# Conditioning weights laid out transposed in a hybrid decoder layer: each shift and scale column as one sum along the free axis

### What does this kernel compute?

```python
mod = einsum('bd,de->be', silu(c), w_ada) + b_ada        # c (8,1024), w_ada (1024, 3*1024)
shift, scale, gate = split(mod, 3)
h = rms_norm(x, norm_pre) * (1 + scale) + shift          # x (8, 2048, 1024)
xa, ga, q, k, v, gb = split(h @ w_in)                    # six parts of 512 columns
ya = rms_norm(rg_lru(conv4(xa)) * silu(ga))              # recurrent half
yb = rms_norm(dilated_attention(rotary(q), rotary(k), v) * silu(gb))   # 3 patterns, 8 heads
x = x + gate * rms_norm(concat(ya, yb) @ w_out, norm_post)
```

### What was edited?

`w_ada` comes in three pieces: shift and scale transposed (`w_adaT`: 16 pieces of 128 columns x 1024, scale and shift in turn), and the gate part apart. c comes as a row too, is spread over the partitions by two matmuls (`spread_c`) and goes through Silu into `SCR`. Each column of shift or scale is then one VectorE multiplication with a sum along the free axis. The first four blocks of x are fetched ahead of the conditioning weights, the later ones wait for the q weights; the angle arithmetic runs ahead of the sums, the masks behind the first convolution; ScalarE modulates all eight parts of the first `hT`, one by one as their columns come, and the first projection takes them one by one. The table `wbd` is half as wide. `FILL` stays as it is.

```diff
 # host
-w_ada
+w_adaT = np.stack([w_ada2[:, D:2 * D].T.reshape(8, 128, D), w_ada2[:, 0:D].T.reshape(8, 128, D)], axis=1).reshape(2 * D, D)
+w_adag = w_ada2[:, 2 * D:]
-wbd = np.zeros((128, 2, 4, 128), np.float32)
+wbd = np.zeros((128, 2, 4, 64), np.float32)
 # SyncE
+            sp.dma_start(out=c_row, in_=crow_d).then_inc(sem("ld_crow"), 16)
+            sp.dma_start(out=posi, in_=pos_d).then_inc(sem("ld_pos"), 16)
             sp.dma_start(out=pp, in_=pp_d).then_inc(sem("ld_pp"), 16)
...
-            ld_ada(0)
-            sp.dma_start(out=posi, in_=pos_d).then_inc(sem("ld_pos"), 16)
-            ld_x(0)
+            for t in range(4):
+                ld_x(t)
+            for n in range(16):
+                ld_ada(n)
+            sp.dma_start(out=wbd.rearrange("p g m -> p (g m)"), in_=wbd_d).then_inc(sem("ld_wbd"), 16)
             sp.dma_start(out=mask32, in_=mask_d).then_inc(sem("ld_mask"), 16)
-            for t in range(1, 4):
-                ld_ada(t)
-                ld_x(t)
-            for t in range(4, 8):
-                ld_ada(t)
-            sp.dma_start(out=wbd.rearrange("p g m -> p (g m)"), in_=wbd_d).then_inc(sem("ld_wbd"), 16)
+            sp.wait_ge(sem("ld_wq"), 16)
             for t in range(4, NB):
                 ld_x(t)
 # GpSimd
-            pool.wait_ge(sem("ld_wada4"), 16)
+            pool.wait_ge(sem("ld_wada10"), 16)
             load_x(0, 0)
             load_x(1, 0)
-            pool.wait_ge(sem("ld_wada6"), 16)
+            pool.wait_ge(sem("ld_wada13"), 16)
             load_w("v")
             load_w("q")
 # TensorE
-            def ada_columns():
-                pe.wait_ge(sem("v_acc"), 8)
-                for i in range(16):
-                    ins = pe.matmul(bank(5, i, i + 1), lhsT=acc[:, i * 128:(i + 1) * 128], rhs=ones32[:, 0:1], start=True, stop=True)
+            def spread_c():
+                pe.wait_ge(sem("ld_crow"), 16)
+                for h in range(2):
+                    ins = pe.matmul(bank(2 + h), lhsT=ones32[0:1, :], rhs=c_row[:, h * 512:(h + 1) * 512], start=True, stop=True)
...
                 for kc in range(8):
+                    if s == 0 and g == 0:
+                        pe.wait_ge(sem("a_hT"), kc + 1)
                     ins = pe.matmul(o, lhsT=WX[g][:, cj, kc, :], rhs=hT[:, kc, tc * 512:(tc + 1) * 512], start=(kc == 0), stop=(kc == 7))
 # ScalarE
+            act.wait_ge(sem("t_crow"), 1)
+            act.activation(out=SCR, in_=ps[:, 1024:2048], func=AF.Silu).then_inc(sem("a_scr"), 1)
+            act.wait_ge(sem("v_ang"), 9)
+            act.activation(out=SN, in_=ANG, func=AF.Sin).then_inc(sem("a_sin"), 1)
...
-            hT_even(0, (0, 2))
+            for kc in range(8):
+                p, kk = kc // 2, kc % 2
+                act.wait_ge(sem("t_xT"), p + 1)
+                act.wait_ge(sem("v_mod"), 2 * kc + 2)
+                act.activation(out=hT[:, kc, 0:512], in_=bank16(tr_bank(("x", 0, p)))[:, kk * 512:(kk + 1) * 512],
+                               func=AF.Identity, scale=smc(SM_G1 + kc), bias=smc(SM_SHIFT + kc)).then_inc(sem("a_hT"), 1)
 # VectorE
-            for kc in range(3):
-                ada_sum(kc)
-            ada_sum(3)
-            x_norm(0)
-            for kc in range(4, 8):
-                ada_sum(kc)
...
+            def ada_sum(n):
+                dve.wait_ge(sem("ld_wada%d" % n), 16)
+                if n == 0:
+                    dve.wait_ge(sem("a_scr"), 1)
+                dve.scalar_tensor_tensor(out=wadaT[n], in0=wadaT[n], scalar=1.0, in1=SCR, op0=ALU.mult, op1=ALU.mult,
+                                         accum_out=smc(SM_RAW + n)).then_inc(sem("v_acc"), 1)
+            def ada_column(n):
+                kc = n // 2
+                dve.wait_ge(sem("v_acc"), n + 1)
+                if n % 2 == 0:
+                    dve.tensor_scalar(out=smc(SM_G1 + kc), in0=smc(SM_RAW + n), scalar1=ppc(PP_NPRE + kc), scalar2=smc(SM_B1 + kc),
+                                      op0=ALU.mult, op1=ALU.add).then_inc(sem("v_mod"), 1)
+                else:
+                    dve.tensor_tensor(out=smc(SM_SHIFT + kc), in0=smc(SM_RAW + n), in1=ppc(PP_BSH + kc), op=ALU.add).then_inc(sem("v_mod"), 1)
...
             wrap(5)
-            dve.wait_ge(sem("t_modc"), 1)
...
-            hT_odd(0, (1, 3))
+            ada_sum(0)
+            x_norm(0)
+            for n in range(1, 16):
+                ada_sum(n)
+                ada_column(n - 1)
+            ada_column(15)
...
-                if s < NS:
-                    conv(s)
+                conv(s)
+                if s == 0:
+                    trig_end()
```

More of the change, by code:

```diff
@@ L37 @@
 SM_SC, SM_G1, SM_SHIFT, SM_C4, SM_N4, SM_N8, SM_SS, SM_STD, SM_RSTD = 0, 8, 16, 24, 28, 32, 36, 52, 68
-SM_CARRY, SM_ONE, SM_SSP, SM_STDP, SM_RSTDP, SM_POSF, SM_SP, SM_HB, SM_LNH = 84, 88, 96, 112, 128, 144, 160, 164, 172
+SM_CARRY, SM_ONE, SM_SSP, SM_STDP, SM_RSTDP, SM_POSF, SM_SP, SM_HB, SM_LNH, SM_B1, SM_RAW = 84, 88, 96, 112, 128, 144, 160, 164, 172, 173, 181
 FILL = [[("q", 2 * s), ("v", 2 * s), ("q", 2 * s + 1), ("v", 2 * s + 1)] for s in range(6)]
@@ L67, in build_program @@
     pos_d = nc.dram_tensor("pos", [128, NB], I32, kind="ExternalInput").ap()
-    wada_d = nc.dram_tensor("w_ada", [D, 3 * D], F32, kind="ExternalInput").ap()
+    wadaT_d = nc.dram_tensor("w_adaT", [2 * D, D], F32, kind="ExternalInput").ap()
+    wadag_d = nc.dram_tensor("w_adag", [D, D], F32, kind="ExternalInput").ap()
+    crow_d = nc.dram_tensor("c_row", [1, D], F32, kind="ExternalInput").ap()
     rows_d = nc.dram_tensor("rows", [1, 4 * D], F32, kind="ExternalInput").ap()
@@ L72, in build_program @@
     wout_d = nc.dram_tensor("w_out", [D, D], F32, kind="ExternalInput").ap()
-    wbd_d = nc.dram_tensor("wbd", [128, 8 * 128], F32, kind="ExternalInput").ap()
+    wbd_d = nc.dram_tensor("wbd", [128, 8 * 64], F32, kind="ExternalInput").ap()
     mask_d = nc.dram_tensor("maskT", [128, 256], F32, kind="ExternalInput").ap()
@@ L113, in build_program @@
         o_small = alloc(208)
-        o_wbd = alloc(1024)
+        o_wbd = alloc(512)
         yT = b16v(o_yT, 8 * S).rearrange("p (e t) -> p e t", e=8)
@@ L123, in build_program @@
         sm = f32v(o_small, 208)
-        wbd = f32v(o_wbd, 1024).rearrange("p (g m) -> p g m", g=8)
+        wbd = f32v(o_wbd, 512).rearrange("p (g m) -> p g m", g=8)
         def smc(c0, n=1):
@@ L175, in tanh_a @@
             return RR[s % 2] if s < NS - 2 else (T1, T2)[s % 2]
-        o_wada = [o_QT, o_QT + 2048, o_V, o_V + 2048, o_LT, o_LT + 2048, o_LT + 4096, o_KT + 2048]
-        wada_sl = [f32v(o, 2048) for o in o_wada]
-        acc = f32v(o_R, 2048)
+        wadaT = [f32v(o + i * D, D) for o, n in ((o_LT, 6), (o_KT + 2048, 2), (o_QT, 4), (o_V, 4)) for i in range(n)]
+        SCR = f32v(o_R, D)
+        c_row = f32v(o_R + D, D, 0, 1)
         xs = [f32v(o_sgb + s * D, D) for s in range(4)]
@@ L272, in transpose_read @@
             if u[0] == "x":
-                return [("v_hT" if u[2] % 2 else "a_hT", 4 * u[1] + 2 * (u[2] // 2) + 2)]
+                if u[1] == 0:
+                    return [("a_hT", 2 * u[2] + 2)]
+                return [("v_hT", 4 * u[1] + 2 * (u[2] // 2) - 2) if u[2] % 2 else ("a_hT", 4 * u[1] + 2 * (u[2] // 2) + 6)]
             if u[0] == "gn":
@@ L334, in _, with ld_ada @@
         def _(sp):
+            sp.dma_start(out=c_row, in_=crow_d).then_inc(sem("ld_crow"), 16)
+            sp.dma_start(out=posi, in_=pos_d).then_inc(sem("ld_pos"), 16)
             sp.dma_start(out=pp, in_=pp_d).then_inc(sem("ld_pp"), 16)
-            def ld_ada(kc):
-                sp.dma_start(out=wada_sl[kc], in_=wada_d[kc * 128:(kc + 1) * 128, 0:2 * D]).then_inc(sem("ld_wada%d" % kc), 16)
+            def ld_ada(n):
+                sp.dma_start(out=wadaT[n], in_=wadaT_d[n * 128:(n + 1) * 128, :]).then_inc(sem("ld_wada%d" % n), 16)
             def ld_x(blk):
@@ L361, in _ @@
                     sp.wait_ge(sem("v_accg"), kc - 1)
-                sp.dma_start(out=wg_sl[kc % 2], in_=wada_d[kc * 128:(kc + 1) * 128, 2 * D:3 * D]).then_inc(sem("ld_wg%d" % (kc % 2)), 16)
+                sp.dma_start(out=wg_sl[kc % 2], in_=wadag_d[kc * 128:(kc + 1) * 128, :]).then_inc(sem("ld_wg%d" % (kc % 2)), 16)
             for i in range(2):
@@ L420, in _ @@
             pool.memset(ones64, 1.0).then_inc(c, 1)
-            pool.wait_ge(sem("ld_wada4"), 16)
+            pool.wait_ge(sem("ld_wada10"), 16)
             load_x(0, 0)
             load_x(1, 0)
-            pool.wait_ge(sem("ld_wada6"), 16)
+            pool.wait_ge(sem("ld_wada13"), 16)
             load_w("v")
             load_w("q")
[L428 to L432, removed]
+            load_x(0, 1)
+            load_x(1, 1)
+            load_x(0, 2)
+            load_x(1, 2)
+            load_x(0, 3)
+            load_x(1, 3)
+            pool.wait_ge(sem("v_acc"), 16)
             for cj in range(4):
@@ L495, in x_transpose @@
                 ins.then_inc(sem("t_xT"), 1)
-            def ada_columns():
```

(74 more changed lines are left out.)

### What does the profiler show before the change?

The page is one execution under the profiler, slowest core; times in us unless marked ns, Lnnn a source line. Parts: engine busy times, 40 slices in busy tenths (PEclk is TensorE's granted clock), DMA queues, the critical chain, the costliest instruction groups (busy, mean ns, idle before and its releaser), DMA issues.

```text
span 502.9 us, 10453 instructions; the slowest of 8 cores (499.2 to 502.9 us)
## 1 busy us (share of the span) xinstructions
PE 387.4 (77%) x3596; PEld 198.7 (40%) x3596; DVE 370.9 (74%) x513; ACT 354.6 (71%) x558; POOL 59.0 (12%) x76
## 2 busy tenths in 40 slices
PE   0024689959858995989979768778978888997994
PEld 0024334424323442334434323445555665543441
DVE  1586748486686878898889855689688897577776
ACT  3110578977978987586877797987778998755552
POOL 1022000000000010000000000024244544500000
PEclk9999999969979999799999999766789999998999
DMA  8999955050020256022180004400460000466796
GB/s 231 335 324 210 210 100 153 0 167 2 1 83 2 72 104 119 1 84 52 34 206 5 2 0 177 160 2 3 75 96 3 3 5 1 128 207 209 284 299 214
DMA packets 15779, 54.86 MB, mean 109 GB/s; under 512 B 1648, under 2 KB 3824, under 8 KB 14064
## 3 DMA queue, kind: packets, MB, share of 16 engines
q1 hardware_dynamic: 12960, 45.81, 29.1%
q0 software_dynamic: 2768, 8.39, 10.1%
HBM read 52.10 MB, written 10.49 MB: 124 GB/s over the span
## 4 chain that ended last, share of the span: by engine, by line
PE 32%; ACT 21%; DVE 19%; issue 13%; DMA 11%; SPq 1%; POOL 1%; DVEq 1%; ACTq 0%; POOLq 0%
DMA big<-x 11%; PE ps L700 9%; PE ps L536 6%; PE ps L517 4%; ACT big L900 4%; PE ps L657 3%; DVE big L1203 3%; PE ps L531 3%; DVE big L1109 3%; PE ps L628 2%; ACT L784 2%; DVE big L1139 2%; ACT big L720 2%; ACT big L784 1%; DVE big L1141 1%
## 5 line engine op out<-in xcount | busy, mean ns | idle before, releaser
L536 PE MATMUL ps<-big 128*128 128x512 bf16 x384 | 92.6, 392 | 8.8 <-DVE big L1141 8.8
L900 ACT ACTIVATE big<-ps 128x1024 bf16<-128x1024 f32 x76 | 75.0, 1028 | 10.1 <-PE ps L628 9.9
L1203 DVE TENSOR_TENSOR big<-big 128x1024 bf16<-128x1024 bf16 x76 | 63.2, 867 | 16.6 <-ACT big L900 16.4
L517 PE MATMUL ps<-big 128*128 128x512 bf16 x256 | 64.7, 408 | 8.1 <-ACT big L734 4.3
L657 PE MATMUL ps<-big 128*64 128x128 bf16 (+2 forms) x1136 | 59.1, 245 | 12.2 <-DVE big L1203 9.8
L700 PE MATMUL ps<-big 128*128 128x512 bf16 x256 | 57.6, 387 | 3.5 <-DVE big L1260 3.5
L536 PEld LDWEIGHTS ps<-big 128*128 128x128 bf16 x384 | 37.5, 100 | 55.2 <-issue 17.4
L628 PE MATMUL ps<-big 64*128 64x32 bf16 (+1 forms) x984 | 45.5, 225 | 7.8 <-ACT big L900 5.9
L517 PEld LDWEIGHTS ps<-big 128*128 128x128 bf16 x256 | 25.0, 103 | 52.6 <-issue 30.1
L628 PEld LDWEIGHTS ps<-big 64*128 64x128 bf16 x984 | 33.0, 137 | 30.7 <-issue 30.7
L493 PE MATMUL ps<-big 128*128 128x128 bf16 x128 | 11.9, 269 | 39.8 <-DVE big L1005 38.0
(11 more groups left out here) (120 smaller groups left out, 636.8 us busy)
## 6 DMA issues: line engine op xcount, KB each, us to landing
big<-x SPq DMA_DIRECT2D x32, 512.0 KB, 6.0
big<-w_ada SPq DMA_DIRECT2D x8, 1024.0 KB, 18.9
out<-big SPq DMA_DIRECT2D x15, 512.0 KB, 3.1
big<-w_att POOLq DMA_DIRECT2D x4, 1024.0 KB, 14.2
big<-w_ada SPq DMA_DIRECT2D x8, 512.0 KB, 4.7
big<-vscr SPq DMA_DIRECT2D x2, 2048.0 KB, 9.8
big<-w_lru POOLq DMA_DIRECT2D x8, 256.0 KB, 29.2
vscr<-big SPq DMA_DIRECT2D x1, 2048.0 KB, 13.4
```

Source lines behind the costliest of these rows:

```text
L517: ins = pe.matmul(o, lhsT=WX[g][:, cj, kc, :], rhs=hT[:, kc, tc * 512:(tc + 1) * 512], start=(kc == 0), stop=(kc == 7))
L536: ins = pe.matmul(o, lhsT=hT[:, kc, i * 128:(i + 1) * 128], rhs=W_[:, kc, :], start=(kc == 0), stop=(kc == 7))
L900: act.activation(out=Pt[pt], in_=view(ps[:, sb_ * 512:sb_ * 512 + 1], [[512, 2], [1, 512]]), func=AF.Exp, scale=0.125).then_inc(sem("a_e"), 1)
L1203: dve.tensor_tensor(out=pv, in0=pv, in1=mview, op=ALU.mult).then_inc(sem("v_p"), 1)
```

### How fast was the old version?

| | before |
|---|---|
| time, median of 3 runs | 505.07 us (503.06 to 505.88) |
| profiled execution, its own time | 504.4 us |
| its span on the slowest core | 502.9 us |
| PE / DVE / ACT / POOL busy | 77% / 74% / 71% / 12% |
| mean granted TensorE clock, per core | 0.909 to 0.930 |
| DMA moved | 54.86 MB |

### What happened to the run time?

Change in run time: +1.2%.

| | before | after |
|---|---|---|
| time, median | 504.93 us (503.06 to 505.88, 4 runs) | 510.67 us (509.83 to 511.02, 4 runs) |
| ratio to before, 95% interval | | 1.0116 [1.0084, 1.0147] |
| spans of the eight cores, profiled execution | 499.2 to 502.9 us | 505.4 to 508.2 us |
| PE / DVE / ACT / POOL busy | 77% / 74% / 71% / 12% | 77% / 73% / 71% / 12% |
| mean granted TensorE clock, per core | 0.909 to 0.930 | 0.887 to 0.927 |

The kernel became 5.7 us slower.

A forecast was written before the change was run, and what follows sets the result against it. Full DMA engines, until about 67 us, were taken to keep most of the front's 13 us from the end; squares 1.5 to 4.5 us earlier plus about 1 us for TensorE summed to 4 us: 501.0 us, range 496.0 to 505.0.

The forecast's parts named there:

- a term of the sum: ScalarE's squares of x's second block: q weights land near 52 us, x starts then, squares end 1.5 to 4.5 us earlier.
- the old wait for x: Before the change, ScalarE's four squares of x's second block wait for x until 66.7 us; the last ends near 70.2.
- the term for TensorE being ahead in slot 1: TensorE, being ahead in slot 1 after the change, adds about 1 us to the gain.
- the front: Conditioning sums to first projection: TensorE's fold goes, the first projection ends near 45.5 us instead of 58.9, 13 us earlier.
- most of it does not reach the end: Most of the 13 us gained by the first projection is lost later; 4 us remain.
- the first wall: DMA engines stay full until the 25th slice of 2.75 us, about 67 us, at up to 350 GB/s.
- The other side: Queued x loads get a small share, land near 70; squares end near 72, about 507 us; slower by over 0.5%: 0.10.

### Why was the prediction wrong: the held x loads came 6 us late?

**The cause of the outcome.** The change makes the loads of the second block of x (four fetches of 512 KB) wait until the weights of the q projection have landed, and leaves the recurrent projection weights to compete with them. x lands late, ScalarE's four squares of it stand ahead of everything in slot 1, and the last of them starts at 73.3 us instead of 67.4 (medians over eight cores); VectorE's normalisation behind them starts 5.9 us later, and the cores' spans are 5.4 to 6.3 us longer (507.4 us against 501.1 to 502.0; here and below medians of the cores whose granted clock was at least 0.885). This one wait, put alone into the old kernel, gave the same: 507.7 us. Without it, the changed kernel's cores took 503.1 us, and with the wait kept but the last four recurrent weight fetches put behind x, 501.4 us. So it is x's place among the transfers, shown from both sides, and neither the layout nor the sums.

**The step that failed** is a term of the sum: that the q weights would have landed "near 52" and x would start then, so that the squares would end 1.5 to 4.5 us earlier. No row was named for the 52; the trace of the kernel before had put 19.4 us to landing on the two fetches of 1 MB, v and then q, which from their issue at 36 to 37 us means 56 on the mean of the two. In the changed kernel the first fill, which waits for q, started at 57.0 to 59.4 us on its eight cores. The rest of the term held: 5.2 MB from 57 us at 340 GB/s are 15 us, and the last square started at 71.92 us on the slowest core. With 57 in place of 52 the same sum has the squares end between 70.7 and 73.7 us. Against 70.2 on the slowest core before, that is a loss of 0.5 to 3.5 us. On a median core the last square had started 1.7 us earlier before, and the q weights landed 1.3 us later after, which makes it 3.5 to 6.5 us; measured are 5.9.

**Also misread: the old wait for x.** The prediction said that ScalarE's squares already waited for x until 66.7 us before. They did not: on all cores they ran back to back, 1.04 us apart, behind the evacuation of the v block (ScalarE's copy of it out of PSUM). On the slowest core the last of the four fetches, issued at 31.22 us, landed 35.45 us later, at 66.67, and its square started only at 69.03, behind the other three; on the other cores 1.1 to 1.8 us lay between the two. So x had been in time with little to spare, and a longer delay of it had to count. The chain view names the last release, also where the engine was still busy with earlier work.

**And missing: the term for TensorE being ahead in slot 1**, put at about 1 us. On the slowest cores TensorE did come to slot 1's projections earlier, at 67.94 us against 69.95, but then it waited 6.47 us for VectorE's normalisation before the next transposes, against 1.56 before:

```profile
67.94 3.63 PE L526 MATMUL ps<-big 128*128 128x512 bf16 x16
78.04 1.86 PE L499 MATMUL ps<-big 128*128 128x128 bf16 x16 [6.47 <-DVE big L1005]
```

**Right: the front.** TensorE's sums over the partitions (6.96 us of fp32 matmuls) went, the last weight piece landed near 42 us again (41.63), a sum took 1.22 us, and the first projection, forecast to end near 45.5, began its last matmul at 44.15. On the median it started 13 us earlier (41.8 against 54.7).

**Right: most of it does not reach the end, but the first wall was named only in part.** Most of the 13 us was lost in TensorE's wait for the q weights, 10.16 us on the slowest core: the first fill (the q and v blocks behind the first projections) started at 58.3 us, 1.7 us earlier than before. In every variant of the changed kernel its median was between 57.3 and 59.2 us, and no variant's cores were faster than those of the kernel before by more than 0.6 us. With x not held and four weight fetches behind it as well, the cores took 502.2 us: no gain is left, as ScalarE then waits for the v block of that fill, and the fill itself runs slower behind the gap: on the eight cores ScalarE's first square started 5.5 to 7.2 us after the fill did, against 4.2 in the kernel before.

**The other side was named**, as the strongest way to a slower kernel: x gets a small share beside the weights and lands late, about 507 us. A slower kernel was given one chance in ten; the time was 510.67. Its reason was a part of it: with x still held but four weight fetches out of its way, the last square came 5.2 us earlier. The late start at 57 us was the other part: with the hold alone taken out it came 4 us earlier.

**The sharing.** Beside the recurrent weights the fetches of x released their squares some 2.6 us apart, which for 512 KB is 200 GB/s. The Trainium skill, on the page "DMA: Bandwidth & Descriptors", section "Queues, rings and completion order", says that each DMA engine takes turns, packet by packet, between the queues that have work for it. The traces fit it, though they show no single packets: the wait for the q weights kept x from taking its turns until 57 us, and the recurrent weights landed 22.5 us after their issue instead of 29.2 (medians of eight fetches). That was earlier than slots 2 and 3 could use them: the last landed by 70.4 us, and the projections of slot 2 started at 90.68.

### What carries over to other kernels?

While the DMA engines are full, the order of fetches decides who waits, and holding one fetch back only helps if its reader can wait: here x fed squares that stand ahead of a whole slot in ScalarE's program order, and holding x brought the q weights only 0.9 us (1.9 when the changed kernel was run again). Put to the back what is needed last (here the recurrent weights of slots 2 and 3), not what is needed next by an engine with much behind it. Take the landing of a fetch from the time to landing of the same fetch in the trace, and read the wait that you mean to shorten on a core of median speed.

### What was not expected of the hardware?

A mask of 128 KB, queued behind the conditioning weights beside the weights of the other queue, took 32.3 us to land (8.2 before, where it stood near the head of its queue); VectorE waited 2.20 us for it at 55 us, at no cost here: it then stood idle for another 4.67 us until TensorE's first q block came. The view of DMA of the kernel after, and VectorE in order of time:

```profile
big<-maskT SPq DMA_DIRECT2D x1, 128.0 KB, 32.3
```

```profile
55.16 0.23 DVE L1083 CAST big<-big 128x128 bf16<-128x128 f32 x1 [2.20 <-DMA big<-maskT]
...
60.76 0.69 DVE L1158 TENSOR_TENSOR big<-ps,big 128x512 f32<-128x512 f32 x1 [4.67 <-PE ps L545]
```

TensorE's clock was granted at 0.50, the lower of its two levels, when the first projections came after 15.69 us of idling, and again behind the 10.16 us gap (busy us of each engine by stretch of the kernel after, then the granted clock, DMA share, GB/s):

```profile
40.00:44.00 4.00, 3.15 (x7) 0.97 (x7) 2.37 (x7) 0.96 (x2) 0.54 (x5) 0.50 1.13 196
...
56.00:60.00 4.00, 2.98 (x8) 1.06 (x9) 0.09 (x1) 0.00 (x0) 0.00 (x0) 0.50 1.08 171
```

The 32 matmuls of the first fill took 9.75 us, against 7.07 in the kernel before, where the granted clock was 1.00 from 61 to 69 us:

```profile
61.70 7.07 PE L536 MATMUL ps<-big 128*128 128x512 bf16 x32
```

It is not the cause of the loss: with four weight fetches behind x they took 9.20 us on one core, and the cores took 501.4 us, about as before the change. But it used up the head start: in that run the first fill started 2.2 us earlier than in the kernel before (57.8 against 60.0, medians), and ScalarE's first square came at 64.2 against 64.3. What the early fill would bring at the higher clock, no run here shows.
